# Middle even layer, input side: a new order of its tiles, and a decay root without a reciprocal

## The edit

Values, the low-rank logits, keys and queries are computed first, the recurrence's x tiles after them, and the gelu (y) and gate (g) tiles alternate with the attention's states, scores, outputs and sums. The gates' matmuls join the ring of banks, all seven state products of a head pair are written before the states are read, and values and gates are kept in two raw weight buffers that are held until the stage ends. The root's argument, 1 - a^2, was 2s/(1+s) with s = tanh; it becomes (1 + a^2) * s, with a^2 squared on ScalarE. TensorE's program goes from one stage to the next without the barrier, with waits of its own. The programs of ScalarE are reordered to match.

```diff
+        if c == k.FIRST.get(("even_in",), -2) + 2:
+            k.HOLD_RAW["gla"] = [r for r in range(RAW_SLOTS) if raw_holds[r][0][1] not in (c - 1, c - 2)]
+            for r in k.HOLD_RAW["gla"]:
+                raw_age[r], raw_holds[r] = n + len(EVEN_ORDER), [("raw free", ("hold", "gla"))]
...
-EVEN_ORDER = (0, 1, 10, 4, 5, 2, 3, 8, 9, 6, 7)
-EV_RING = ("x0", "x1", "x2", "x3", "z", "q0", "l0", "q1", "k0", "k1", "y0", "y1", "y2", "y3", "l1", "g0", "g1", "g2", "g3")
-EV_CHUNK = {"x": 0, "z": 2, "q": 3, "k": 4, "y": 5, "v": 7, "g": 9}
+EVEN_ORDER = (8, 9, 10, 5, 4, 0, 1, 2, 3, 6, 7)
+EV_RING = ("z", "l0", "k0", "k1", "q0", "q1", "l1", "x0", "x1", "x2", "x3", "a0", "i0", "a1", "i1", "y0", "y1",
+           "a2", "i2", "a3", "i3", "y2", "y3", "g0", "g1", "g2", "g3")
+EV_CHUNK = {"v": 0, "z": 2, "k": 3, "q": 4, "x": 5, "y": 7, "g": 9}
...
-    return EV_RING.index(name) % 4
+    return (EV_RING.index(name) + 1) % 4
+
+
+def chunk_place(n):
+    return 4 + n % 4, n // 4 * 2 * P
...
     def gates(m):
         pe.wait_ge(*k.after("rg"))
-        if m == 0:
-            pe.wait_ge(*k.after("ada picked", 1, 5))
         pe.wait_ge(*k.after("conv", m))
-        if m >= 2:
-            pe.wait_ge(*k.after("gates out", m - 2))
-        for g in range(2):
-            mm = pe.matmul(k.PS[:, 4 + 2 * (m % 2) + g, :], k.H[:, XT, (4 * g + m) * P:(4 * g + m + 1) * P], k.LC[:, m % 2, :],
+        for g, name in enumerate((f"a{m}", f"i{m}")):
+            bank_free(name)
+            mm = pe.matmul(k.PS[:, ring_bank(name), :], k.H[:, XT, (4 * g + m) * P:(4 * g + m + 1) * P], k.LC[:, m % 2, :],
...
-    def value_rows():
-        pe.wait_ge(*k.after("gates out", 2))
-        pe.wait_ge(*k.after("gates out", 3))
-        for q in range(2):
-            n = c + EV_CHUNK["v"] + q
-            wh, wl = chunk_pair(k, pe, n)
-            for t in range(XT):
-                for f in range(4):
-                    w = slice(f * HALF, f * HALF + HALF)
-                    mm = products(pe, k.PS[:, 4 + t, :], k.XH[:, 4 * q + f, t * P:(t + 1) * P], k.XL[:, 4 * q + f, t * P:(t + 1) * P],
-                                  wh[:, w], wl[:, w], q == 0 and f == 0, q == 1 and f == 3)
-            mm.then_inc(*T.step("used", n))
-        T.mark("ev v")
+    def value_part(q, t):
+        pair = k.WH[k.W_AT[c + q]], k.WL[k.W_AT[c + q]]
+        mm = part_rows(k, pe, 0, t, q, 4 + t, k.XH, k.XL, pair)
+        if q:
+            mm.then_inc(*T.step("ev v", t))
+        elif t == XT - 1:
+            mm.then_inc(*T.step("used", c))
...
     def kv_chunks(j):
-        pe.wait_ge(*k.after("gv out", XT - 1))
-        pe.wait_ge(*k.after("k end out", 1))
+        if j:
+            pe.wait_ge(*k.after("state", 0, NCH - 2))
+        else:
+            pe.wait_ge(*k.after("gv out", XT - 1))
+            pe.wait_ge(*k.after("k end out", 1))
         for n in range(NCH - 1):
-            if n >= 4:
-                pe.wait_ge(*k.after("state", j, n - 4))
-            elif j == 1:
-                pe.wait_ge(*k.after("state", 0, n + 4 if n < 3 else 3))
+            bank, at = chunk_place(n)
             r = slice(GCH * (n % 2), GCH * (n % 2) + GCH)
-            pe.matmul(k.PS[:, 4 + n % 4, 0:2 * P], k.KET[r, j, n // 2, :],
-                      k.GV[r, n // 2, 2 * j * P:(2 * j + 2) * P], start=True, stop=True).then_inc(*T.step("kv chunk", j, n))
+            mm = pe.matmul(k.PS[:, bank, at:at + 2 * P], k.KET[r, j, n // 2, :],
+                           k.GV[r, n // 2, 2 * j * P:(2 * j + 2) * P], start=True, stop=True)
+        mm.then_inc(*T.step("kv chunks", j))
...
-    tile("x0")
-    tile("x1")
-    tile("x2")
-    gates(0)
-    tile("x3")
-    gates(1)
+    for q in range(2):
+        chunk_pair(k, pe, c + q)
+        for t in range(XT - 1):
+            pe.wait_ge(*k.after("u lo", 0, t, 0))
+            value_part(q, t)
+    pe.wait_ge(*k.after("u lo", 0, XT - 1, DK // 2))
+    value_part(0, XT - 1)
     low_rank()
+    value_part(1, XT - 1)
+    T.mark("used", c + 1)
+    gate_logits(0)
+    tile("k0")
+    tile("k1")
     tile("q0")
-    gate_logits(0)
     tile("q1")
-    tile("k0")
-    gates(2)
-    tile("k1")
-    gates(3)
+    gate_logits(1)
     for m in range(4):
-        tile(f"y{m}")
-    gate_logits(1)
-    value_rows()
-    for m in range(3):
-        tile(f"g{m}")
+        tile(f"x{m}")
     turn_k_end(0)
     turn_k_end(1)
-    tile("g3")
+    gates(0)
+    gates(1)
     kv_chunks(0)
+    tile("y0")
     kv_chunks(1)
+    tile("y1")
+    gates(2)
+    gates(3)
+    tile("y2")
+    tile("y3")
     scores(0)
     scores(1)
+    tile("g0")
+    output(0)
+    output(1)
+    tile("g1")
+    sums(0)
+    sums(1)
+    tile("g2")
+    scores(2)
+    scores(3)
+    tile("g3")
+    output(2)
+    output(3)
     first_rows_tensor(k, pe)
-    for h in (0, 2):
-        if h:
-            scores(h)
-            scores(h + 1)
-        output(h)
-        output(h + 1)
-        sums(h)
-        sums(h + 1)
+    sums(2)
+    sums(3)
...
+        act.wait_ge(*A.now())
+        act.activation(k.XR[:, m, 0:SEQ], k.LA[:, m % 2, :], ACT.Square).then_inc(*A.step("decay squared", m))
...
-        s, u = k.LS[:, m % 2, :], k.XR[:, m, 0:SEQ]
-        dve.wait_ge(*k.after("tanh", m))
-        do(dve.tensor_scalar, u, s, 1.0, None, ALU.add)
-        do(dve.reciprocal, u, u)
-        do(dve.scalar_tensor_tensor, out=s, in0=s, scalar=2.0, in1=u, op0=ALU.mult, op1=ALU.mult)
+        s = k.LS[:, m % 2, :]
+        dve.wait_ge(*k.after("decay squared", m))
+        do(dve.scalar_tensor_tensor, out=s, in0=k.XR[:, m, 0:SEQ], scalar=1.0, in1=s, op0=ALU.add, op1=ALU.mult)
...
     dve.memset(k.XR[:, :, 0:3], 0.0).then_inc(*V.step())
     split_low(k, dve, c + 2)
     lam()
+    finish_rows(k, dve, -1)
+    split_low(k, dve, c + 3)
+    forget_start(0)
+    split_low(k, dve, c + 4)
+    forget_end(0)
+    split_low(k, dve, c + 5)
+    decayed(0)
+    forget_start(1)
+    split_low(k, dve, c + 6)
+    forget_end(1)
+    split_low(k, dve, c + 7)
+    decayed(1)
+    do(dve.memset, k.ST[:, :, 0, :], 0.0)
     conv(0)
-    finish_rows(k, dve, -1)
     conv(1)
-    split_low(k, dve, c + 3)
+    states(0)
     input_gated(0)
-    split_low(k, dve, c + 4)
     input_gated(1)
+    split_low(k, dve, c + 8)
+    conv(2)
+    conv(3)
+    states(1)
     inner(0)
     inner(1)
-    conv(2)
-    conv(3)
-    forget_start(0)
-    split_low(k, dve, c + 5)
+    split_low(k, dve, c + 9)
     scanned(0)
     scanned(1)
-    forget_end(0)
-    split_low(k, dve, c + 6)
     input_gated(2)
     input_gated(3)
     inner(2)
-    split_low(k, dve, c + 7)
     inner(3)
-    decayed(0)
-    split_low(k, dve, c + 8)
-    forget_start(1)
+    masked(0)
+    masked(1)
+    split_low(k, dve, c + 10)
     scanned(2)
     scanned(3)
-    split_low(k, dve, c + 9)
     for m in range(RGT):
         rg_out(m)
-    forget_end(1)
-    split_low(k, dve, c + 10)
-    decayed(1)
-    do(dve.memset, k.ST[:, :, 0, :], 0.0)
     split_low(k, dve, c + 11)
-    states(0)
-    states(1)
-    V.mark("states done")
-    masked(0)
-    masked(1)
+    head(0)
+    head(1)
+    masked(2)
+    masked(3)
+    split_low(k, dve, c + 12)
     for m in range(RGT):
-        dve.wait_ge(*k.after("mix hi", m))
-        low(k, dve, k.XL[:, m, 0:SEQ], k.XR[:, m, 0:SEQ], k.XH[:, m, 0:SEQ], "mix lo", m)
-    split_low(k, dve, c + 12)
-    for h in (0, 2):
-        if h:
-            masked(h)
-            masked(h + 1)
-        head(h)
-        head(h + 1)
-        for n in (h, h + 1):
-            dve.wait_ge(*k.after("mix hi", 4 + n))
-            low(k, dve, k.XL[:, 4 + n, 0:SEQ], k.GT[:, n % 2, :], k.XH[:, 4 + n, 0:SEQ], "mix lo", 4 + n)
+        mixed_low(m, k.XR[:, m, 0:SEQ])
+    mixed_low(4, k.GT[:, 0, :])
+    mixed_low(5, k.GT[:, 1, :])
+    head(2)
+    head(3)
+    mixed_low(6, k.GT[:, 0, :])
+    mixed_low(7, k.GT[:, 1, :])
+    V.mark("raw free", ("hold", "gla"))
...
     pair = chunk_pair(k, pe, c + 1)
     for t in range(XT):
+        pe.wait_ge(*k.after("gla root" if t < 2 else "gla o read", 2 + t % 2))
         mm = part_rows(k, pe, 1, t, 0, 4 + t, k.XH, k.XL, pair)
     mm.then_inc(*k.T.step("used", c + 1))
+    pe.wait_ge(*k.after("mix lo", DK - 1))
     last_rows_end(k, pe, 0, c, k.XH, k.XL)
...
-    k.GV = k.at("gla_v", [P, XT, SEQ], lc)
-    k.GS = k.at("gla_g", [P, GH, SEQ], k.end)
-    k.KET = k.at("gla_k_end", [P, 2, XT, P], yr)
-    k.AT = k.at("gla_scores", [P, 2, SEQ], k.end)
+    raw = [k.RAW0 + r * CW * 4 for r in k.HOLD_RAW.get("gla", (0, 1))]
+    k.GV = k.at("gla_v", [P, XT, SEQ], raw[0])
+    k.GS = k.at("gla_g", [P, GH, SEQ], raw[1])
+    k.KET = k.at("gla_k_end", [P, 2, XT, P], yr + 2 * SEQ * 4)
+    k.AT = k.at("gla_scores", [P, 2, SEQ], lc)
...
-UNBARRED = [("tensor", "moe"), ("tensor", "even_in"), ("tensor", "mlp"), ("tensor", "fox_in")]
+UNBARRED = [("tensor", "moe"), ("tensor", "even_in"), ("tensor", "even_out"), ("tensor", "mlp"), ("tensor", "fox_in")]
```

(131 more changed lines are left out.)

## The computation

```
proj = u @ w_in;  xr, yr, q, k, v, g, zl = split(proj)
r = sigmoid(blocks(conv(xr)) @ w_a + b_a);  i = sigmoid(blocks(conv(xr)) @ w_x + b_x)
log_a = 8 * r * log_sigmoid(lam)
a = exp(log_a);  in = sqrt(-expm1(2 * log_a)) * (i * conv(xr))
h = scan(h = a * h + in);  rg_out = h * gelu(yr)
b = cumsum in chunks of 64 of log_sigmoid(zl @ w_up + b_up) / 16
att = tril((q * exp(b)) @ (k * exp(-b)).T);  kv = (k * exp(b_last - b)).T @ v
state = exp(b_last) * state + kv;  o = att @ v + (q * exp(b)) @ state_before
mix = [rg_out, rms_norm(o) * silu(g)];  y = mix @ w_out
```

## The kernel as it stood

| | |
|---|---|
| measured runs | 2530.25 us median (2517.27 to 2535.28) |
| profiled execution, its span | 2516.9 us |
| TensorE (PE) busy | 2273.0 us, 90% |
| VectorE (DVE) busy | 1244.3 us, 49% |
| ScalarE (ACT) busy | 782.9 us, 31% |
| in the chain that ended last | PE 75%, DVE 16%, ACT 4%, DMA 2% |
| PE busy from 1160 to 1200 us | 35.95 of 40 us |
| PE's longest wait, 1200 to 1360 us | 10.4 us, for DVE x_low |

### Its profile

The page is one execution under the profiler, slowest core; times in us unless marked ns, Lnnn a source line. Parts: engine busy times, 40 slices in busy tenths (PEclk is TensorE's granted clock), DMA queues, the critical chain, the costliest instruction groups (busy, mean ns, idle before and its releaser), DMA issues.

```text
span 2516.9 us, 27896 instructions
## 1 busy us (share of the span) xinstructions
PE 2273.0 (90%) x10800; PEld 1578.8 (63%) x10800; DVE 1244.3 (49%) x1835; ACT 782.9 (31%) x1367; POOL 126.3 (5%) x154
## 2 busy tenths in 40 slices
PE   5899996988989999699779999999978888999997
PEld 5533334876843333467557888877657766788886
DVE  5411115556641111587466456568737845633455
ACT  4211113455201111463134223234326633422321
POOL 1111110000011111000000000000000000000000
PEclk9999997999879999899689999999989989999999
DMA  7889977210879996812013344322100031322320
GB/s 274 321 340 385 400 289 281 81 51 1 317 281 376 384 385 244 319 65 98 17 50 129 131 151 151 116 84 85 67 17 1 1 134 67 117 79 98 117 76 34
DMA packets 90851, 416.22 MB, mean 165 GB/s; under 512 B 16600, under 2 KB 16960, under 8 KB 51408
## 3 DMA queue, kind: packets, MB, share of 16 engines
q1 hardware_dynamic: 71024, 373.26, 38.7%
q0 software_dynamic: 19696, 41.17, 4.5%
HBM read 516.34 MB, written 31.98 MB: 218 GB/s over the span
## 4 chain that ended last, share of the span: by engine, by line
PE 75%; DVE 16%; ACT 4%; DMA 2%; issue 2%; POOL 0%; DVEq 0%; ACTq 0%; POOLq 0%
PE psum L109 15%; PE psum L111 15%; PE psum L110 15%; PE psum L875 14%; PE psum L898 7%; DVE w_low L316 2%; PE psum L865 2%; ACT w_high L292 1%; DVE w_low L1039 1%; DVE rg_in L2373 1%; PE psum L588 1%; DVE gla_head L2373 1%; DMA rows<-in_rows 1%; PE psum L885 1%; PE psum L2775 1%
## 5 line engine op out<-in xcount | busy, mean ns | idle before, releaser
L316 DVE TENSOR_TENSOR w_low<-raw,w_high 128x2048 fp32r<-128x2048 f32 (+2 forms) x110 | 245.5, 2238 | 246.8 <-ACT w_high L292 232.3
L109 PE MATMUL psum<-x_high,w_high 128*128 128x512 f32 x848 | 347.9, 410 | 18.4 <-DVE x_low L1039 10.2
L110 PE MATMUL psum<-x_high,w_low 128*128 128x512 f32 x848 | 339.1, 400 | 0.0
L111 PE MATMUL psum<-x_low,w_high 128*128 128x512 f32 x848 | 337.5, 398 | 0.0
L292 ACT ACTIVATE w_high<-raw 128x2048 fp32r<-128x2048 f32 (+2 forms) x110 | 204.7, 1870 | 293.5 <-PE psum L111 277.8
L109 PEld LDWEIGHTS psum<-x_high,w_high 128*128 128x128 f32 x848 | 160.3, 189 | 66.0 <-ACT u_tile L1827 7.7
L111 PE MATMUL psum<-w_low,mlp_high 128*128 128x512 f32 x512 | 201.7, 394 | 0.0
L110 PE MATMUL psum<-w_high,mlp_low 128*128 128x512 f32 x512 | 200.7, 392 | 0.0
L109 PE MATMUL psum<-w_high,mlp_high 128*128 128x512 f32 x512 | 199.1, 389 | 1.3 <-DVE mlp_low L1039 1.3
L110 PEld LDWEIGHTS psum<-x_high,w_low 128*128 128x128 f32 x848 | 160.3, 189 | 43.8 <-issue 6.4
L111 PEld LDWEIGHTS psum<-x_low,w_high 128*128 128x128 f32 x848 | 160.3, 189 | 39.1 <-issue 0.8
(11 more groups left out here) (553 smaller groups left out, 4022.8 us busy)
## 6 DMA issues: line engine op xcount, KB each, us to landing
raw_in_x<-in_moe SPq DMA_DIRECT2D x72, 1024.0 KB
raw<-in_moe SPq DMA_DIRECT2D x72, 1024.0 KB
raw<-in_mlp SPq DMA_DIRECT2D x64, 1024.0 KB
raw_in_high<-in_moe SPq DMA_DIRECT2D x54, 1024.0 KB
raw_in_low<-in_moe SPq DMA_DIRECT2D x54, 1024.0 KB
raw<-in_ada SPq DMA_DIRECT2D x48, 1024.0 KB
raw_extra<-in_moe SPq DMA_DIRECT2D x36, 1024.0 KB
raw<-in_evin SPq DMA_DIRECT2D x10, 1024.0 KB
```

What stands on the lines that cost most here:

```text
L109: pe.matmul(out, ah, bh, start=first, stop=False)
L110: pe.matmul(out, al, bh, start=False, stop=False)
L111: return pe.matmul(out, ah, bl, start=False, stop=last)
L316: dve.tensor_tensor(wl[:, 0:w], k.RAW[k.RAW_AT[c]][:, 0:w], wh[:, 0:w].bitcast(F32), ALU.subtract).then_inc(*k.V.step("low", c))
```

## Timing with the edit

Change in run time: -0.84%.

| | before | after |
|---|---|---|
| median of 18 runs each | 2521.43 us | 2506.32 us (2489.79 to 2513.39) |
| ratio, 95% interval | | 0.9916 (0.9896 to 0.9936) |
| profiled execution, its span | 2516.9 us | 2506.4 us |
| the stretch | 258.8 us | 239.1 us |
| TensorE busy in the stretch | 218.2 us | 210.2 us |

The change is faster by 0.84%, 21 us by the ratio; the two medians lie 15 us apart. The forecast was 36 us and over 1%. The time is inside the forecast's range. That forecast was counted from a median of 2530.25 us over three runs; the median of 18 runs of the same kernel is 2521.43 us, so the gain is the fairer measure, and it is a little over half of the forecast.

A forecast was written before the change was run, and what follows sets the result against it. TensorE was taken to bound the stage's first part, its waits on VectorE the last. 52 + 4 - 10 - 5 - 5 = 36 us gained, so 2494 us, range 2476 to 2514 us.

The forecast's parts named there:

- over 1%: Whole kernel: faster by over 1%, chance 0.78; within 1% 0.18; slower by over 1% 0.04.
- TensorE's waits and its clock at the stage's end: Mostly 1200 to 1280 us: some 32 us idle and about 20 us of clock, about 52 us to be had.
- 20 us lost to the lower clock: From 1200 to 1280 us: TensorE's busy time at granted clocks of 0.67, 0.74, 0.52 and 0.50, worth about 20 us.
- A new wait of about 10 us for the sigmoid of the third gate pair: Third gelu tile waits through the new bank ring: TensorE stands about 10 us, then runs slow, about 5 us more.
- Value blocks of three token tiles: Stage's entry, 1040 to 1060 us: they need only those tiles and fill 4 us of the 9.5 us missing.
- Other small waits, 5 us: In the new order: conv before gates and the heads' roots, about 5 us against the gain.
- The reciprocals: VectorE ahead of the scans: dropping four (13.4 us) and their additions shortens the chain; no term in the sum.
- The rival, starved weights for 56 us: Two of four raw buffers held: about eight later chunks some 7 us late each, 2550 us; slower by over 1% 0.04.

## Review

### Why the prediction was right in direction and too high in size

The main cause of the measured gain is the end of the stage: the attention's scores, outputs and sums now stand between wide gate tiles, and the output projection's second block runs while the last heads are normalised. With that end alone put back as it was, the kernel took 2524.21 us, a ratio of 0.9995 (0.9966 to 1.0023) to the kernel before, and the stretch from the landed gate row to the first moments behind the projection was 262.6 us, against 239.1 us with the change and 258.8 us before it. In four steps, each the difference of two traces whose kernels differ by that part:

| step | us |
|---|---|
| gate without a reciprocal, in the old order (258.8 to 250.9) | -7.9 |
| values, keys and queries first, with the old end (250.9 to 262.6) | +11.7 |
| attention's steps between the gate tiles (262.6 to 243.9) | -18.7 |
| no barrier ahead of the output projection (243.9 to 239.1) | -4.8 |
| the whole change (258.8 to 239.1) | -19.7 |

The timed ratios of the same kernels (0.9945, 0.9995, 0.9915 and 0.9916) put the steps at about -14, +13, -20 and 0 us: the same signs for the first three, with the last below what they resolve. The sizes depend on the order of the steps: the reciprocals are 7.9 us as the first step and 6.2 us as the last. So the new end is worth more than the whole gain (23.5 us), and the reciprocals pay for 7.9 of the 11.7 us that the new first part costs.

Point by point, as the forecast put it:

- **TensorE's waits and its clock at the stage's end can be had back, 52 us: the mechanism was right, the amount was not.** The waits of 9.5 and 10.4 us at the end went, and in 80 us at the stage's end TensorE was busy for 73.7 us where it had been for 56.2. But over the whole stretch its idle time fell by 11.6 us only (40.5 to 28.9 us) and its busy time by 8.1 us (218.2 to 210.2 us), since new waits came in.
- **Of 20 us lost to the lower clock all come back but for 5 us, 15 us in net: wrong, and the largest miss.** Only 8.1 us of busy time came back. TensorE was busy without a break through the outputs of two heads, products of 64 rows and 64 columns with ones of 128 x 128 between, and still fell to a granted clock of 0.50 after 4.6 us and after 6.0 us of them, for 9.9 and 6.2 us (1.2 where 2.4 GHz is full). A wide tile on either side of a pair did not prevent it. With a tile, or half a block of rows, between the two outputs as well, the clock stayed at 1.00 from 1204 to 1262 us and the stretch was 7.5 us shorter, with the same products. The timed ratio of that kernel, 0.9900 (0.9870 to 0.9930), does not resolve this from 0.9916. The Trainium skill, "TensorE: Matmul & The Clock Gate", section "A second HAM failure mode: psum-queue depth-cycling", describes a kernel in which TensorE goes back and forth between the two clocks over very short idle times between groups of matmuls. The trace neither shows nor rules out such idle times, since it has the engine busy for 9.9 of 9.9 us.
- **A new wait of about 10 us for the sigmoid of the third gate pair, and a slow clock behind it for 5 us: the wait right, the clock's cost too high.** The wait was 11.2 us, and 5.8 us at a clock of 0.50 followed it, which cost half of that, 2.9 us. The Trainium skill, "TensorE: Matmul & The Clock Gate", section "HAM oscillation — how this bites in real kernels", says that work behind a long wait starts at the low clock; the trace agrees, with 0.50 from 1183.2 to 1189.0 us. The third gelu tile stands four places behind that sigmoid's tile in the ring of four PSUM banks, so it needs the same bank. With the third and fourth gelu tile ahead of these gates, in the ring too, the wait went and the stretch was 11.5 us shorter. That is the size of what the new order of the first part costs, +11.7 us in the table; no run moved these tiles under the old end, so that the two are one is argued and not shown.
- **Value blocks of three token tiles fill 4 us of the entry: wrong, it was 0.** The first wide product came 16.9 us into the stretch in both kernels. TensorE's program has the transposes of the fourth tile and 32 modulation products (5.69 us) ahead of the values, so it could not start earlier on tiles that were ready. These 32 products were the last thing ahead of the first wide one in the chain of work; before the change, that was ScalarE's work on the tiles.
- **Other small waits, 5 us: too low.** The conv, key and head waits were 4.4 us (3.0, 1.0 and 0.4), and a wait of 5.9 us was overlooked. ScalarE and VectorE split the projection's last two weight chunks only behind the barrier, 2.3 us each on VectorE; before, the second block of rows ran there, and now it has already run. With these splits moved ahead of the last heads the wait was gone.
- **The reciprocals only as a shorter chain in front of the scans, with no term of their own.** They had a price. Alone in the old order they were worth 7.9 us; put back in the new order, they lengthened the wait for the sigmoid from 11.2 to 18.9 us and the stretch by 6.2 us. Of the 7.9 us, 5.9 us are two waits (3.8 and 2.1 us) that the forecast had counted among the 52 us for the new order. A reciprocal took 3.35 us where a product of the same tile took 0.69 us. The Trainium skill, "VectorE: DVE Perf Modes", section "First, the fixed hardware budget", says that it runs as an iterative divide with a repeat count of 8; in the trace it took 4.8 times as long as the product.
- **The rival, starved weights for 56 us: it did not come.** In the stretch of the changed kernel no wait of TensorE was put down to a transfer of weights. With the last splits moved forward, the first chunk of the MLP, whose buffer had been held, stood on VectorE's path (5.54 us of transfer, 1.93 and 2.30 us of splits), and the 5.9 us saved on the wait gave 0.5 us. So the buffers that are held can cost, but behind another wait.

The misses add up: 7 us of clock, 4 us at the entry, 1.2 and 5.3 us of waits, 17.5 us together, and 36 less 17.5 is 18.5 us against 19.7 us measured. By these terms the kernel is faster by 0.84% (0.64 to 1.04%) and not by the over 1% that was held likely.

What stays open: how much of the 4.8 us for the barrier and of the 7.5 us for the outputs holds over many executions, as each rests on one trace on either side and the timed ratios do not resolve it; why the timed cost of the reciprocals put back, about 14 us, is over twice what the stretch shows; and why exactly the clock falls within the outputs. No run has the three improvements (gelu tiles ahead of the gates, outputs apart, splits ahead) together.

### What to carry to other kernels

Small products put between wide tiles cover the waits of other engines, but the outputs of a pair of heads in a row can still cost the clock, as they did here: look at the granted clock of the windows, and try to set such groups apart where it falls. When tiles share a ring of banks, write down for each tile which earlier tile frees its bank and what that one waits for, and put tiles whose predecessors are free first. When work is moved ahead of a barrier, look at what it had been covering behind it. And price an operation on VectorE by its row in the trace: a reciprocal here took 3.35 us, and going without four of them was worth 6 to 8 us.

### What the runs showed of the hardware that was not expected

The granted clock fell to 0.50 while TensorE was recorded as busy without a break: in 1209.5 to 1219.4 us for 9.9 of 9.9 us, behind 4.6 us at 1.00 of products of 64 rows and 64 columns alternating with ones of 128 x 128; from 1243.8 to 1250.0 us it did so again. With half as many of them in a row, and wide products between, it stayed at 1.00 from 1204 to 1262 us.
